# A decoder layer on eight cores: key units in two halves, down projection with the activations held

## The chip, the cores and the metric

One Trainium2 chip (trn2), 8 cores. Each core computes 64 of the 512 tokens; the cores exchange nothing. The metric is device time in microseconds (us) of the slowest core.

## What is computed

A hybrid decoder layer with d_model 1024: two token mixers side by side (dilated window attention with three groups of 8 heads of 64, and a gated linear recurrence, HGRN2, with 4 heads of 128), merged by gates, and then a gated ConvFFN (2816 hidden). Cut to what matters here:

```python
h = rms_norm(x, pre_mix_norm)
attn_cols, hg_cols, gate_cols = split(h @ w_in)
y_attn = attention_branch(attn_cols, rel_bias)          # K, Q, V of groups 0, 1, 2
y_hgrn = hgrn2_branch(hg_cols, lb, norm_w)              # F, I, HQ, OG
merged = g0 * (y_attn @ w_branch_attn) + g1 * (y_hgrn @ w_branch_hgrn)
x = x + rms_norm(merged @ w_out, post_mix_norm)
h = rms_norm(x, pre_ffn_norm)
u = h @ w_up                                            # causal conv of width 3, bias
x = x + rms_norm((gelu(gate) * val) @ w_down, post_ffn_norm)
```

## The kernel before

Everything is float32 and written by hand, engine by engine, with semaphores. All weights come as one stream of 75 units of 1 MB (128 partitions x 2048), listed in UNITS; unit n is loaded by SyncE (load, L460) in that order into a slot (5 slots in a ring at first, 19 at the end, as other tiles are done with), and each load waits until the unit that held its slot is done. TensorE takes the units in the same order.

Two kinds of unit matter:

- Units over the past (F, I, K1, K2, K0, V0, in past_unit) serve all 512 tokens, or the last 194 (K0, V0). They are computed in three fp32r passes (function three, L940 to L942) on weights split in two: ScalarE writes the high part w_hi (L534, two slots) and VectorE the low part w_lo (L655), both a unit ahead by the table SPLIT_AT, at the top of the step of the unit that runs, in front of all that the engine reads in that step. A past unit has two parts, each into a PSUM bank of its own; a part of K1 or K2 is 24 matmuls of 512 columns.
- Query units (HQ, OG, G, Q1, Q2, Q0, BH, BA, WO, U, in query_unit) serve 66 tokens: the weights are the stationary operand in tiles of 64 columns, the 66 tokens stream past. A unit is 32 float32 matmuls (L1107), alternately on the two halves of the array's columns; the profile shows 64 records, since each float32 matmul runs as two. Two units (i even, i odd) make one result bank.

Result banks 0 to 2 are used in turn (FILLS, plan_banks); before a part starts, TensorE waits until VectorE (or ScalarE, for I and V0) has read the part that had the bank. VectorE and ScalarE run through the units in order, one step a unit, and the side work hangs at steps by name: KT_AFTER (transposes of the keys of the recurrence, copied to kdT by ScalarE), STATE_AFTER, INTRA_AFTER, OUT_AFTER (recurrence_out, which signals o_done), ONORM_AFTER, O_DIAG (VectorE writes rs_diag), YH_AFTER (TensorE waits for rs_diag, broadcasts it by one matmul, L1266, and VectorE writes yh), SCORES_AFTER (three groups of scores). SyncE waits for o_done before it loads unit AFTER_OUT, and at AFTER_OUT + 2 it first loads x_tok (2 MB, L480). Six later units wait for the last value unit (AFTER_PAST).

In the last part 22 up units (U) and 11 down units (D) alternate, two U and one D, D two pairs late. A down unit (down_unit, L1120) is 32 matmuls with the weights stationary in tiles of 128 x 64 and the 64 activations of a_raw streaming; it leaves y by feature in two banks. The tail squares y on ScalarE (L637, L640), copies it on VectorE, turns it by token with eight transposes (L1294), sums the squares with eight matmuls (L1131), takes the root on GpSimd (L496) and writes the output in two halves of 64 x 512 (L932), each stored when it is ready.

```python
UNITS = [("F", 0), ("F", 1), ("I", 0), ("G", 0), ("G", 1), ("G", 2), ("G", 3), ("I", 1), ("HQ", 0), ("HQ", 1), ("G", 4), ("G", 5),
         ("K1", 0), ("G", 6), ("G", 7), ("OG", 0), ("OG", 1), ("K1", 1), ("Q1", 0), ("Q1", 1), ("K2", 0), ("Q2", 0), ("Q2", 1),
         ("K2", 1), ("Q0", 0), ("Q0", 1), ("K0", 0), ("K0", 1), ("BH", 0), ("V0", 0), ("V0", 1), ("BH", 1)]
```

Of the kernel before, what the change touches and what calls it, by code (L numbers as in the profile page):

```python
# [22 lines left out]
F32 = mybir.dt.float32  # L23
# [74 lines left out]
def plan_banks():  # L100

    banks, ring = [], list(range(FIRST_BANKS))
    for q, (n, i) in enumerate(FILLS):
        if q < FIRST_BANKS:
            b = q
        else:
            b = next(r for r in ring if r < FILL_BANKS)
        if b in ring:
            ring.remove(b)
        ring.append(b)  # L110
        banks.append(b)
# [30 lines left out]
AFTER_OUT, AFTER_SCORES, AFTER_PAST, AFTER_NEAR, AFTER_TURNS, AFTER_PV = 26, 34, 38, 44, 45, 50  # L142
# [19 lines left out]
def slot_plan(base, extra, once, skip=None):  # L162
    slots, before, uses = [], [], []
    ring, last, count = list(range(base)), {}, {}
    for n in range(N_UNITS):
# [5 lines left out]
        if n not in once:  # L171
# [14 lines left out]
            AT["K2", 1]: ("K0", 0), AT["Q0", 0]: ("K0", 1), AT["K0", 1]: ("V0", 0), AT["BH", 0]: ("V0", 1)}  # L186
# [37 lines left out]
def build(nc, A):  # L224
    ctx = ExitStack()
    with ctx:
# [63 lines left out]
        x2_tok = place("x2_tok", [OWN, DM], F32, table_at)  # L290
        out_sb = place("out_sb", [OWN, DM], F32, table_at + 4 * KB)
# [1108 lines left out]
```

## Time and profile before

| | us |
|---|---|
| three runs, median | 380.43 |
| lowest, highest | 378.28, 382.37 |
| profiled execution | 381.05 |
| its span on the slowest core (6) | 379.2 |
| spans of the 8 cores | 366.8 to 379.2 |
| TensorE busy | 321.6 (85%) |
| VectorE, ScalarE, GpSimd busy | 165.1, 77.8, 16.1 |
| HBM read | 85.74 MB |

The profile is of one execution, on its slowest core. 1.85 us of the execution lie around the span. PE is TensorE's matmuls, PEld its weight loads, which overlap them; a record's duration there includes its way through the array, so the pace of a run of records is read from the starts. "issue" is time in which an engine waited for nothing that the profile shows.

### The profile page before, as it was taken

How to read it: one execution, taken by the hardware profiler on the slowest of the kernel's cores; microseconds unless marked ns; L12 is line 12 of the kernel's file. 1: busy time of each engine (PE TensorE's matmuls, PEld its weight loads, DVE VectorE, ACT ScalarE, POOL GpSimd, SP SyncE). 2: the span in 40 equal slices, each digit the busy share in tenths (PEclk: the TensorE clock that was granted, in tenths of full speed). 3: DMA queues.
4: the chain of work that ended last, by engine and by line, in shares of the span. 5: the costliest groups of instructions: out<-in, count | busy, mean ns of one | idle time of the engine just before them, and what ended most of it. 6: DMA issues, size and time to landing. Idle time of an engine off the chain costs nothing.

```text
span 379.2 us, 11509 instructions; the slowest of 8 cores (366.8 to 379.2 us)
## 1 busy us (share of the span) xinstructions
PE 321.6 (85%) x5290; PEld 290.7 (77%) x5290; DVE 165.1 (44%) x300; ACT 77.8 (21%) x127; POOL 16.1 (4%) x28
## 2 busy tenths in 40 slices
PE   6999996988956999999799799987686668669994
PEld 2688896977846888988699789977566668669993
DVE  4493999012004429244467632232143541235454
ACT  4652330033020202022022732220000220000110
POOL 0011026000000000010000000010000000000000
PEclk9999699998985999999899899998969898898999
DMA  7999309999063435399949069999999999960001
GB/s 175 299 331 330 140 4 253 263 280 288 4 245 128 185 111 223 102 316 322 371 163 378 18 207 315 331 334 319 354 328 348 344 328 349 340 283 3 3 5 30
DMA packets 14113, 86.77 MB, mean 229 GB/s; under 512 B 1792, under 2 KB 1920, under 8 KB 4592
## 3 DMA queue, kind: packets, MB, share of 16 engines
q1 hardware_dynamic: 13088, 83.52, 65.0%
q0 software_dynamic: 832, 2.40, 3.1%
q8 instruction: 42, 0.69, 0.8%
q10 hardware_dynamic: 144, 0.11, 0.1%
q14 instruction: 7, 0.06, 0.1%
HBM read 85.74 MB, written 0.28 MB: 227 GB/s over the span
## 4 chain that ended last, share of the span: by engine, by line
PE 76%; issue 10%; DMA 5%; DVE 5%; ACT 2%; SPq 0%; DVEq 0%; ACTq 0%
PE ps L1107 26%; PE ps L940 9%; PE ps L942 9%; PE ps L941 9%; PE ps L1120 6%; DMA raw<-in_stream 5%; PE ps L1058 5%; PE ps L1003 3%; PE ps L1067 3%; PE ps L1161 1%; PE ps L1223 1%; DVE w_lo L655 1%; ACT w_hi L534 1%; PE ps L1131 1%; PE ps L1184 1%
## 5 line engine op out<-in xcount | busy, mean ns | idle before, releaser
L1107 PE MATMUL ps<-h,raw 128*64 128x66 f32 x1408 | 49.8, 234 | 14.2 <-issue 13.0
L1107 PEld LDWEIGHTS ps<-h,raw 128*64 128x64 f32 x1408 | 47.8, 149 | 15.3 <-issue 15.2
L1107 PE MATMUL ps<-xq,raw 128*64 128x66 f32 x1152 | 41.9, 238 | 12.2 <-issue 12.2
L1107 PEld LDWEIGHTS ps<-xq,raw 128*64 128x64 f32 x1152 | 39.8, 152 | 14.6 <-issue 14.3
L940 PE MATMUL ps<-xw_hi,w_hi 128*128 128x512 f32 (+1 forms) x128 | 48.1, 376 | 0.0
L941 PE MATMUL ps<-xw_lo,w_hi 128*128 128x512 f32 (+1 forms) x128 | 46.9, 367 | 0.0
L942 PE MATMUL ps<-xw_hi,w_lo 128*128 128x512 f32 (+1 forms) x128 | 46.9, 367 | 0.0
L655 DVE TENSOR_TENSOR w_lo<-raw,w_hi 128x2048 fp32r<-128x2048 f32 x10 | 22.9, 2292 | 41.5 <-ACT w_hi L534 41.3
L534 ACT ACTIVATE w_hi<-raw 128x2048 fp32r<-128x2048 f32 x10 | 19.1, 1914 | 77.0 <-DMA raw<-in_stream 45.0
L940 PE MATMUL ps<-w_hi,xw_hi 128*128 128x256 f32 (+1 forms) x96 | 29.1, 303 | 0.9 <-DVE HF L749 0.9
L1120 PE MATMUL ps<-a_raw,raw 128*64 128x64 f32 x704 | 25.2, 233 | 5.1 <-issue 4.3
L941 PE MATMUL ps<-w_lo,xw_hi 128*128 128x256 f32 (+1 forms) x96 | 28.4, 296 | 0.0
L942 PE MATMUL ps<-w_hi,xw_lo 128*128 128x256 f32 (+1 forms) x96 | 28.4, 296 | 0.0
L1120 PEld LDWEIGHTS ps<-a_raw,raw 128*64 128x64 f32 x704 | 24.1, 148 | 5.6 <-issue 5.6
L940 PEld LDWEIGHTS ps<-xw_hi,w_hi 128*128 128x128 f32 x128 | 24.9, 194 | 4.5 <-issue 0.6
L941 PEld LDWEIGHTS ps<-xw_lo,w_hi 128*128 128x128 f32 x128 | 25.0, 195 | 3.9 <-issue 0.2
L942 PEld LDWEIGHTS ps<-xw_hi,w_lo 128*128 128x128 f32 x128 | 24.9, 194 | 3.9
L940 PEld LDWEIGHTS ps<-w_hi,xw_hi 128*128 128x128 f32 (+1 forms) x96 | 19.1, 199 | 1.7 <-DVE w_lo L655 1.4
L633 ACT ACTIVATE ge<-cv,par 128x64 f32<-128x64 f32 x22 | 7.7, 348 | 61.5 <-DVE cv L916 61.0
L941 PEld LDWEIGHTS ps<-w_lo,xw_hi 128*128 128x128 f32 (+1 forms) x96 | 19.0, 198 | 0.0
L942 PEld LDWEIGHTS ps<-w_hi,xw_lo 128*128 128x128 f32 (+1 forms) x96 | 18.9, 196 | 0.0
L1058 PE MATMUL ps<-PT,x_tok 128*128 128x136 f32 x128 | 18.1, 287 | 0.8 <-DVE PT L837 0.8
(176 smaller groups left out, 372.8 us busy)
## 6 DMA issues: line engine op xcount, KB each, us to landing
raw<-in_stream SPq DMA_DIRECT2D x73, 1024.0 KB, 15.2
x_raw<-in_xT SPq DMA_DIRECT2D x8, 256.0 KB, 7.6
x_tok<-in_xt SPq DMA_DIRECT2D x1, 2048.0 KB, 16.4
raw<-in_stream SPq DMA_DIRECT2D x4, 256.0 KB, 7.7
raw<-in_stream SPq DMA_DIRECT2D x2, 512.0 KB, 9.0
table<-lines_scratch POOLq DMA_DIRECT2D x8, 128.0 KB, 19.4
table<-lines_scratch POOLq DMA_DIRECT2D x4, 194.0 KB, 11.7
con<-in_consts SPq DMA_DIRECT2D x1, 305.5 KB, 10.4
```

What stands on the lines that cost most here:

```text
L534: tell(act.activation(w_hi[HI[n]][:, :], raw[SLOT[n]][:, :], ACT.Copy), hi_done)
L633: ins = act.activation(ge[u % 2][:, j, :], cv[u % 2][:, j, :], ACT.Gelu, bias=conv[:, 3, 4 * u + j:4 * u + j + 1])
L655: tell(dve.tensor_tensor(w_lo[SLOT[n]][:, :], raw[SLOT[n]][:, :], w_hi[HI[n]][:, :].bitcast(F32), ALU.subtract), lo_done)
L940: pe.matmul(dst, w[0], m[0], start=first and i == 0, stop=False)
L941: pe.matmul(dst, w[0], m[1], start=False, stop=False)
L942: ins = pe.matmul(dst, w[1], m[0], start=False, stop=last and i == len(pairs) - 1)
L1003: pe.matmul(ps[:, 7, :], ones[:, :], qpad[0][:, :, :, :].rearrange("p t r j -> p (t r j)"), start=True, stop=True)
L1058: ins = pe.matmul(z_half(m, r // 2)[:, r % 2, :, :], x_tok[:, r, P * tile:P * (tile + 1)], PT12[:, g, :, r, :], start=True, stop=True)
L1067: ins = pe.matmul(head_values(h), raw[SLOT[n]][:, at + HD * h:at + HD * (h + 1)], z[m % 2][:, h, :, :], start=m == 0 and h < 2, stop=False ...
L1107: ins = pe.matmul(per_query(bank_of(*FILLS[q]), 4)[HD * (t % 2):HD * (t % 2) + HD, t // 2, :], raw[SLOT[n]][:, at:at + HD], src[:, first + ...
L1120: ins = pe.matmul(y_tiles(half)[HD * (t % 2):HD * (t % 2) + HD, t // 2, :], raw[SLOT[n]][:, at:at + HD], a_raw[i % 3][:, f, :], start=i == ...
L1131: ins = pe.matmul(ps[0:rows, bank, 0:2], squares[:, t, :], ones[:, 0:2], start=first and t == tiles[0], stop=last and t == tiles[-1])
```

## The change

Three edits.

1. The order of the units is another one, and in seven past units (I0, I1, K10, K11, K20, K21 and the first K0) the query unit that follows runs between the two parts. ORDER, PLACE and done count the parts in that order, and FILLS follows it. The side work hangs at other steps, and AFTER_OUT is 25 and not 26.
2. A down unit has the activations stationary (128 x 64 of a_raw) and streams 512 columns of weights, 4 matmuls a unit; the output features 0 to 511 go to partitions 0 to 63 of bank 6 and the features 512 to 1023 to partitions 64 to 127 of the same bank. So y stands by token.
3. The tail works on 128 x 512: one Square with the sum along the row, one matmul with a 0/1 matrix (both) that adds the two halves' sums, one root, one product with the norm weights, one output pass, then both stores. x2 is turned by matmuls with the identity into the same two halves.

```diff
-UNITS = [("F", 0), ("F", 1), ("I", 0), ("G", 0), ("G", 1), ("G", 2), ("G", 3), ("I", 1), ("HQ", 0), ("HQ", 1), ("G", 4), ("G", 5),
-         ("K1", 0), ("G", 6), ("G", 7), ("OG", 0), ("OG", 1), ("K1", 1), ("Q1", 0), ("Q1", 1), ("K2", 0), ("Q2", 0), ("Q2", 1),
-         ("K2", 1), ("Q0", 0), ("Q0", 1), ("K0", 0), ("K0", 1), ("BH", 0), ("V0", 0), ("V0", 1), ("BH", 1)]
+UNITS = [("F", 0), ("F", 1), ("I", 0), ("G", 0), ("G", 1), ("I", 1), ("HQ", 0), ("HQ", 1), ("G", 2), ("G", 3), ("K1", 0), ("G", 4),
+         ("G", 5), ("K1", 1), ("G", 6), ("G", 7), ("K2", 0), ("Q1", 0), ("Q1", 1), ("K2", 1), ("OG", 0), ("OG", 1), ("Q2", 0), ("Q2", 1),
+         ("K0", 0), ("Q0", 0), ("Q0", 1), ("K0", 1), ("BH", 0), ("V0", 0), ("V0", 1), ("BH", 1)]
...
+WITH_QUERY = [AT[u] for u in (("I", 0), ("I", 1), ("K1", 0), ("K1", 1), ("K2", 0), ("K2", 1), ("K0", 0))]
...
+ORDER = []
+for _n in range(N_UNITS):
+    if _n - 1 in WITH_QUERY:
+        continue
+    ORDER += [(_n, 0), (_n + 1, 0), (_n, 1)] if _n in WITH_QUERY else [(_n, _i) for _i in range(parts_of(_n))]
+PLACE = {u: at for at, u in enumerate(ORDER)}
...
-AFTER_OUT, AFTER_SCORES, AFTER_PAST, AFTER_NEAR, AFTER_TURNS, AFTER_PV = 26, 34, 38, 44, 45, 50
+AFTER_OUT, AFTER_SCORES, AFTER_PAST, AFTER_NEAR, AFTER_TURNS, AFTER_PV = 25, 34, 38, 44, 45, 50
...
-            AT["K2", 1]: ("K0", 0), AT["Q0", 0]: ("K0", 1), AT["K0", 1]: ("V0", 0), AT["BH", 0]: ("V0", 1)}
+            AT["K2", 1]: ("K0", 0), AT["Q2", 0]: ("K0", 1), AT["Q0", 1]: ("V0", 0), AT["BH", 0]: ("V0", 1)}
...
-KT_AFTER = {AT["I", 1] + t: t for t in range(4)}
-STATE_AFTER, INTRA_AFTER, OUT_AFTER = AT["K1", 1], AT["Q1", 0], AT["K2", 0]
-ONORM_AFTER, O_DIAG, YH_AFTER = AT["Q2", 0], AT["Q2", 1], AT["K2", 1]
-SCORES_AFTER = {AT["Q0", 1]: 1, AT["K0", 0]: 2, AT["BH", 0]: 0}
+KT_AFTER = {AT["I", 1]: 0, AT["HQ", 1]: 1, AT["G", 2]: 2, AT["G", 3]: 3}
+STATE_AFTER, INTRA_AFTER, OUT_AFTER = AT["K1", 1], AT["Q1", 1], AT["K2", 1]
+ONORM_AFTER, O_DIAG, YH_AFTER = AT["OG", 1], AT["Q2", 0], AT["Q2", 1]
+SCORES_AFTER = {AT["K0", 0]: 1, AT["Q0", 1]: 2, AT["BH", 0]: 0}
...
+            sp.wait_ge(out_ready, 1)
             for half in range(2):
-                sp.wait_ge(out_ready, half + 1)
-                cols = slice(512 * half, 512 * half + 512)
-                sp.dma_start(A["out"][:, cols], out_sb[:, cols]).then_inc(out_stored, 16)
+                sp.dma_start(A["out"][:, 512 * half:512 * half + 512], out_sb[OWN * half:OWN * (half + 1), :]).then_inc(out_stored, 16)
...
-            act.wait_ge(half_done, 1)
-            tell(act.activation(y_sq[:, 0, :, :], y_tiles(0), ACT.Square), y_squared)
-            act.wait_ge(half_done, 2)
-            act.wait_ge(y_kept, 2)
-            tell(act.activation(y_sq[:, 1, :, :], y_tiles(1), ACT.Square), y_squared)
+            act.wait_ge(unit_done, done(AT["D", PAIRS - 1]))
+            act.wait_ge(y_zero, 1)
+            tell(act.activation(y_sq[:, :], ps[:, 6, :], ACT.Square, accum_out=y_ss[:, 0:1]), y_squared)
...
             dve.wait_ge(y_squared, 1)
-            tell(dve.tensor_copy(y[:, 0, :, :], y_tiles(0)), y_kept)
...
+            run(dve.tensor_tensor(m_y[:, :], ps[:, 6, :], w_ffn[:, :], ALU.mult))
             dve.wait_ge(y_sums, 1)
-            root(ps[0:OWN, 3, 0:1], DM, OWN)
-            run(dve.tensor_tensor(m_y[:, 512:], ps[0:OWN, 5, :], w_ffn[:, 512:], ALU.mult))
+            root(ps[:, 5, 0:1], DM, P)
             dve.wait_ge(rstd_ready, roots[0])
             dve.wait_ge(x2_kept, 1)
...
+            tell(dve.scalar_tensor_tensor(out_sb[:, :], m_y[:, :], rs[:, 0:1], x2_tok[:, :], ALU.mult, ALU.add), out_ready)
...
                 for j in range(parts_of(n)):
+                    if j == 1 and n in WITH_QUERY:
+                        query_unit(n + 1, *UNITS[n + 1])
                     bank = bank_of(n, j)
...
                 pe.wait_ge(a_ready, 2 * i + 2)
-                for half in range(2):
-                    for f in range(2):
-                        for t in range(8):
-                            at = 1024 * f + 512 * half + HD * t
-                            ins = pe.matmul(y_tiles(half)[HD * (t % 2):HD * (t % 2) + HD, t // 2, :], raw[SLOT[n]][:, at:at + HD],
-                                            a_raw[i % 3][:, f, :], start=i == 0 and f == 0 and t < 2, stop=False, skip_group_check=True)
...
+                for f in range(2):
+                    for half in range(2):
+                        at = 1024 * f + 512 * half
+                        ins = pe.matmul(ps[OWN * half:OWN * (half + 1), 6, :], a_raw[i % 3][:, f, :], raw[SLOT[n]][:, at:at + 512],
+                                        start=i == 0 and f == 0, stop=False, skip_group_check=True)
+                ins.then_inc(unit_done, 1)
...
                 if n == X2_TURN:
                     for t in range(KC):
-                        ins = pe.transpose(ps[0:OWN, 3 + t // 4, P * (t % 4):P * (t % 4) + P], x2[:, t, HALO:], ident)
+                        ins = pe.matmul(ps[OWN * (t // 4):OWN * (t // 4 + 1), 3, P * (t % 4):P * (t % 4) + P], x2[:, t, HALO:], ident,
+                                        start=True, stop=True)
...
+            pe.wait_ge(y_squared, 1)
+            pe.matmul(ps[:, 5, 0:2], c("both"), y_ss[:, :], start=True, stop=True).then_inc(y_sums, 1)
```

SyncE's loads around x_tok, before. raw5 is the slot of K0's first unit, raw6 that of its second:

```order
L460 DMA raw1_50<-in_stream 128x2048 [waits unit_done]
L460 DMA raw2_51<-in_stream 128x2048 [waits unit_done]
L460 DMA raw5_54<-in_stream 128x2048 [waits o_done]
L460 DMA raw6_55<-in_stream 128x2048
L480 DMA x_tok_115<-in_xt 128x4096
L460 DMA raw3_52<-in_stream 128x2048 [waits unit_done]
```

And now. raw1 is the slot of K0's first unit here, raw5 and raw6 those of Q0's two, and raw2, behind x_tok, that of K0's second:

```order
L466 DMA raw0_49<-in_stream 128x2048 [waits unit_done]
L466 DMA raw1_50<-in_stream 128x2048 [waits unit_done]
L466 DMA raw5_54<-in_stream 128x2048 [waits o_done]
L466 DMA raw6_55<-in_stream 128x2048
L486 DMA x_tok_115<-in_xt 128x4096
L466 DMA raw2_51<-in_stream 128x2048 [waits unit_done]
```

Both K0 units stood ahead of x_tok; now one stands ahead of o_done and the other behind x_tok.

VectorE from the output norm of the recurrence on, before (o_raw is the recurrence's output, rs_diag what TensorE broadcasts, w_lo the low part of a coming unit's weights):

```order
L814 TENSOR_SCALAR o_raw_171<-ps,par_137 128x264 [waits var_ready]
L793 TENSOR_TENSOR qpad2_124<-ps,rstd_b_142 128x16x16 [waits unit_done,o_copied]
L794 TENSOR_TENSOR qpad2_124<-ps,rstd_b_142 128x4x2 [waits dve_step]
L823 TENSOR_TENSOR rs_diag_158<-con_138,rs_162 66x264 [waits rstd_ready,fill_read_dve]
L825 TENSOR_TENSOR sl_148<-sl_148,o_raw_171 128x264 [waits o_diag]
L655 TENSOR_TENSOR w_lo5_73<-raw5_54,w_hi1_88 128x2048 [waits hi_done,dve_step]
```

And now, where the split of raw2 is that of K0's second unit:

```order
L658 TENSOR_TENSOR w_lo1_69<-raw1_50,w_hi1_88 128x2048 [waits hi_done,intra_ready]
L758 TENSOR_TENSOR K2_95<-ps,rstd_b_142 128x512 [waits unit_done,lo_done]
L758 TENSOR_TENSOR K2_95<-ps,rstd_b_142 128x512 [waits unit_done,fill_read_dve]
L722 TENSOR_TENSOR sl_148<-ps,half_b_145 128x264 [waits unit_done,fill_read_dve]
L724 SCALAR_TENSOR_TENSOR sl_148<-th_155,sl_148 128x264 [waits silu_tanh,fill_read_dve]
L816 TENSOR_SCALAR var_160<-ps 66x4 [waits o_sum_done,dve_step]
L818 TENSOR_SCALAR o_raw_171<-ps,par_137 128x264 [waits var_ready]
L658 TENSOR_TENSOR w_lo2_70<-raw2_51,w_hi0_87 128x2048 [waits hi_done,o_copied]
L827 TENSOR_TENSOR rs_diag_157<-con_138,rs_162 66x264 [waits rstd_ready,lo_done]
```

A split of weights stood behind rs_diag; now one stands between o_raw and rs_diag.

TensorE in the last part, before: two up units and a down unit, and the first row of the next.

```order
L1107 MATMUL ps<-h2_107,raw1_50 64x66 [waits h2_ready,fill_read_dve,landed1]
L1107 MATMUL ps<-h2_107,raw1_50 64x66 x31
L1107 MATMUL ps<-h2_107,raw2_51 64x66 [waits h2_ready,landed2]
L1107 MATMUL ps<-h2_107,raw2_51 64x66 x31
L1120 MATMUL ps<-a_raw1_134,raw17_66 64x64 [waits a_ready,landed17]
L1120 MATMUL ps<-a_raw1_134,raw17_66 64x64 x31
```

And now a down unit with the up units behind it:

```order
L1118 MATMUL ps<-raw17_66,a_raw1_135 64x512 [waits a_ready,landed17]
L1118 MATMUL ps<-raw17_66,a_raw1_135 64x512 x3
L1106 MATMUL ps<-h2_107,raw18_67 64x66 [waits h2_ready,fill_read_dve,landed18]
L1106 MATMUL ps<-h2_107,raw18_67 64x66 x31
L1106 MATMUL ps<-h2_107,raw6_55 64x66 [waits h2_ready,landed6]
```

A down unit is 4 rows' worth of matmuls where it was 32; the up units are as they were.

## Rows read from the trace of the kernel before

**Rows 1.** The page: TensorE's busy time and records, and DMA in 40 slices.
```profile
PE 321.6 (85%) x5290; PEld 290.7 (77%) x5290; DVE 165.1 (44%) x300; ACT 77.8 (21%) x127; POOL 16.1 (4%) x28
...
DMA  7999309999063435399949069999999999960001
```
**Rows 2.** TensorE's waits: who waited for whom, total, times, longest.
```profile
PE ps L1107 <- issue: 29.5, 13, 7.8
PE ps L1120 <- issue: 4.3, 2, 2.8
...
PE ps L1148 <- ACT kdT L600: 2.4, 1, 2.4
```
**Rows 3.** Chain of waits from 293: start, us, what, times.
```profile
293.03 3.95 PE ps L1107 x127
296.99 2.92 issue
...
303.20 2.02 PE ps L1120 x64
...
306.03 0.52 issue
...
337.60 1.97 issue
```
**Rows 4.** The page: instruction queue (packets, MB, share); issue and landing of x_tok.
```profile
q8 instruction: 42, 0.69, 0.8%
...
x_tok<-in_xt SPq DMA_DIRECT2D x1, 2048.0 KB, 16.4
```
**Rows 5.** Chain of waits from 341: down unit, two up units, down unit.
```profile
341.58 2.86 PE ps L1120 x64
344.44 3.74 PE ps L1107 x128
348.18 1.86 PE ps L1120 x64
```
**Rows 6.** Windows: length, busy us (count) per engine, granted clock, DMA share, GB/s.
```profile
159.50:199.00 39.50, 36.78 (x541) 33.46 (x540) 18.90 (x23) 6.14 (x4) 1.04 (x1) 0.92 0.86 296
254.00:338.50 84.50, 60.00 (x1540) 56.42 (x1541) 27.16 (x68) 8.06 (x18) 1.50 (x3) 0.88 0.99 342
```
**Rows 7.** Chain of waits: first matmul of a key unit; broadcast of rs_diag.
```profile
123.17 0.43 PE ps L940
...
176.77 0.45 PE ps L1266 x2
```
**Rows 8.** Timeline of the tail: last down unit, root on GpSimd, output passes.
```profile
369.49 2.09 PE L1120 MATMUL ps<-a_raw,raw 128*64 128x64 f32 x64 [0.77 <-DVE a_raw L905]
...
374.40 0.54 POOL L496 TENSOR_TENSOR rs<-var,minus_half 64x1 f32<-64x1 f32 x1 [85.92 <-DVE var L650]
375.07 1.52 DVE L932 SCALAR_TENSOR_TENSOR out_sb<-m_y,rs,x_tok 64x512 f32<-64x512 f32 x2
```
**Rows 9.** Timeline behind the recurrence output: next query unit, load of x_tok.
```profile
159.46 3.61 PE L1107 MATMUL ps<-xq,raw 128*64 128x66 f32 x64
...
160.41 0.43 SPq L480 DMA_DIRECT2D x_tok<-in_xt  x1
```
**Rows 10.** Timeline of the first key units: TensorE, ScalarE's and VectorE's splits.
```profile
50.44 2.29 DVE L655 TENSOR_TENSOR w_lo<-raw,w_hi 128x2048 fp32r<-128x2048 f32 x1
...
65.38 1.04 PE L1107 MATMUL ps<-xq,raw 128*64 128x66 f32 x27 [3.12 <-issue]
...
94.16 0.50 PE L940 MATMUL ps<-xw_hi,w_hi 128*128 128x512 f32 x1
...
105.27 3.96 PE L1107 MATMUL ps<-xq,raw 128*64 128x66 f32 x128
...
111.49 1.91 ACT L534 ACTIVATE w_hi<-raw 128x2048 fp32r<-128x2048 f32 x1 [16.20 <-DMA raw<-in_stream]
...
116.98 6.19 PE L1107 MATMUL ps<-xq,raw 128*64 128x66 f32 x128 [7.76 <-issue]
```

More of the change, by code:

```diff
@@ L85, in parts_of, with closes @@
     return 2 if name in PAST and name != "V0" else 1
-def done(n, i=None):
-    return sum(parts_of(m) for m in range(n)) + (parts_of(n) if i is None else i + 1)
-FILLS = [(n, i) for n, (name, u) in enumerate(UNITS) if name != "D" and name not in VALUES and not (name in HALVES and u % 2 == 0)
-         for i in range(parts_of(n))]
+ORDER = []
[4 more added lines that the diff above has]
+PLACE = {u: at for at, u in enumerate(ORDER)}
+def done(n, i=None):
+    return PLACE[n, parts_of(n) - 1 if i is None else i] + 1
+def closes(n):
+    name, i = UNITS[n]
+    return n + 1 if name in HALVES and name != "WO" and i % 2 == 0 else AT["WO", i | 1] if name == "WO" else n
+FILLS = []
+for _n, _i in ORDER:
+    if UNITS[_n][0] != "D" and UNITS[_n][0] not in VALUES and (closes(_n), _i) not in FILLS:
+        FILLS.append((closes(_n), _i))
 FILL_BANKS = 3
@@ L102, in plan_banks @@
     banks, ring = [], list(range(FIRST_BANKS))
[L103 to L109, printed above, removed]
+    for q in range(len(FILLS)):
+        b = q if q < FIRST_BANKS else next(r for r in ring if r < FILL_BANKS)
+        ring.remove(b)
         ring.append(b)
@@ L135, in read @@
 def read(q):
-    return sum(reader(i) == reader(q) for i in range(q + 1))
+    return sum(reader(p) == reader(q) for p in range(len(FILLS)) if FILLS[p] <= FILLS[q])
 BASE_SLOTS = 5
-AFTER_OUT, AFTER_SCORES, AFTER_PAST, AFTER_NEAR, AFTER_TURNS, AFTER_PV = 26, 34, 38, 44, 45, 50
+AFTER_OUT, AFTER_SCORES, AFTER_PAST, AFTER_NEAR, AFTER_TURNS, AFTER_PV = 25, 34, 38, 44, 45, 50
 EXTRA_SLOTS = {AFTER_OUT: 5, AFTER_OUT + 1: 6, AFTER_SCORES: 7, AFTER_SCORES + 1: 8}
@@ L217 @@
 _at = 0
-for _n, _w in (("ident", P), ("keys", KEYS), ("halo", 1), ("causal", CH)):
+for _n, _w in (("ident", P), ("keys", KEYS), ("halo", 1), ("causal", CH), ("both", P)):
     CON[_n] = (_at, _w)
@@ L626, in _ @@
                     act.wait_ge(x2_turned, 1)
-                    run(act.activation(x2_tok[:, 0:512], ps[0:OWN, 3, :], ACT.Copy))
-                    tell(act.activation(x2_tok[:, 512:], ps[0:OWN, 4, :], ACT.Copy), x2_kept)
+                    tell(act.activation(x2_tok[:, :], ps[:, 3, :], ACT.Copy), x2_kept)
                 if n in UP_AFTER:
@@ L657, in _ @@
             run(dve.memset(zero[:, :], 0.0))
+            tell(dve.memset(y_ss[:, :], 0.0), y_zero)
             tell(dve.memset(ones[:, :], 1.0), ones_ready)
@@ L880, in _ @@
                     dve.wait_ge(rstd_ready, roots[0])
-                    tell(dve.tensor_scalar(rs_diag[:, 0, :], ident[0:QN, 0:QN], rs[:, 0:1], None, ALU.mult), norm_diag)
+                    tell(dve.tensor_scalar(rs_diag[:, 0, :], ident[0:QN, 0:QN], rs[0:QN, 0:1], None, ALU.mult), norm_diag)
                     dve.wait_ge(norm_rows, 1)
@@ L1247, in _ @@
                     down_unit(n, i)
-                else:
+                elif n - 1 not in WITH_QUERY:
                     query_unit(n, name, i)
```

56 lines of the change are left out of this document (16 added, 40 removed).

## The prediction

> **What bounds the kernel now.** I read the page's busy shares and slices first [rows 1]. The reader is to see that no engine is full: TensorE is busy 85% of the span, the DMA engines are at 9 for long runs of slices and at 0 to 4 in others, and they are nearly idle in the last four slices, where TensorE still works without a gap [rows 5]. So the bound changes from stage to stage, and I went on by stage.
>
> The waits of TensorE [rows 2] name one large class, "issue": 29.5 us in 13 waits at the query form of matmul (L1107) and 4.3 us in 2 at the down projection (L1120). The chain of waits shows what it is [rows 3]. In the stage where the stream of weights saturates the DMA engines, TensorE runs 127 matmul records (each with a weight load, so about 256 instructions with the waits), stops 0.5 to 3 us, and goes on. From 299.91 (296.99 + 2.92) to 339.57 (337.60 + 1.97) there are six such blocks: 39.66 / 6 = 6.6 us for each, whether the work in it took 3.9 us or, with the slower transposes, 6.1 (gap then 0.52). The queue table has the cause: 42 instruction transfers of 0.69 MB [rows 4], 16.4 KB each, which is 256 instructions of 64 bytes; TensorE has 2 x 5290 = 10580 instructions [rows 1], 41 such blocks. While data saturates the engines a block comes every 6.6 us; where the DMA engines idle, no gap is seen [rows 5].
>
> The windows [rows 6] give the cost: from 254.0 to 338.5 TensorE is busy 60.0 of 84.5 us at a DMA share of 0.99. The stream ends there, and TensorE still has work of its own until 371.58 (369.49 + 2.09 [rows 8]). So the last 115 us are bound first by instruction fetch beside the weight stream and then by TensorE's own pace, never by the arrival of weights: at 338.5 every weight has landed.
>
> **Down projection.** A down unit was 32 matmuls, 64 records and 64 weight loads; it becomes 4 matmuls, 8 records and 8 loads: 16 instructions for 128. Its stream of columns is the same in sum. Price of a wide record: the 66x264 broadcast took 0.45 us for two records [rows 7], 0.225 per 264 columns, so 0.436 for 512. Two column halves of the array do stream side by side now: 64 records of 64 columns take 1.86 us [rows 5], 0.029 each, against 0.055 that one would take by the same row. The order of the records is then half 0, half 0, half 1, half 1; they start in order, so the second record of one half runs beside the first of the other. A lone unit costs 5 x 0.436 = 2.18 us, a further one directly behind it 4 x 0.436 = 1.74. So with its fetches free, a down unit alone gets 0.3 us slower; what it saves is fetches. Bounds for the unit: 1.74 (perfect) and 8 x 0.436 = 3.49 (no overlap).
>
> Sum for this part. Up to D0 (303.2) nothing changes. From 299.91 to the end of the stream are 38.6 us, 5.84 blocks of 6.61 us, 1495 instructions; 54 + 32 of them belong to the rest of the up unit and to the transposes, so 1409 are left, at 128 + 128 + 16 = 272 for two up units and a down unit: 5.2 groups (before: four in 38.4 us, D0 at 303.20 to D4 at 341.58 [rows 3, 5]). Their work, 3.74 + 2.18 = 5.9 us, is under the 7.0 us of their fetches. Left over are 2.8 groups and three down units: 2.8 x 5.92 = 16.6; 2.18 + 2 x 1.74 = 5.7; and the wait for the last gated activations: D10 starts at 369.49 [rows 8], 4.5 us behind the last up unit, less 3.9 for the two units in between, 0.6. The last down unit ends at 338.5 + 22.9 = 361.4, against 371.6: **-10.2 us**.
>
> The Trainium skill, in "Runtime: NRT & Kernel Launch", section "Instruction fetch mechanics", says that instructions come in 16 KiB blocks of 256 while the current block runs, and that crossing a boundary is mostly hidden. The block size agrees with rows 4; "mostly hidden" does not hold beside this stream, by rows 3. If it held, and the gaps were the stream's own doing, the second rival below is what follows.
>
> **Tail.** Between the last down record (371.58) and the output stores lie the copies, transposes and sums; the second half of the output was ready at 375.07 + 1.52 = 376.59 [rows 8]. New chain: Square with its sum 0.15 + 0.59 + 0.2 (the accumulator read), product with the norm weights 0.75 at most, beside it one tiny matmul, then 0.15 of VectorE, the root on GpSimd (0.54 + 0.1), and one output pass 0.75 in place of two: about 3.5 us after the last record, against 5.0. Both stores are then issued back to back, where the first went out 0.75 earlier; I take 0.4 for that. **-1.1 us** (0 to -2). The two-sided turn of x2 is 16 short records for 8 and hidden in a fetch gap.
>
> **The new order of the middle, before the recurrence output (o_done).** It ends at 159.46 [rows 9]. Removed: the 7.76 us wait at 109.23, where VectorE could not read the first key unit before the split of the next key unit's weights, whose data landed at 111.5 [rows 10]; that unit is now three places behind it and not five. With it goes the slow clock behind the wait: 6.19 us for 128 records that took 3.96 before it, 2.2. Then the 2.4 us wait for kdT [rows 2], the fetch gaps before the first key unit (3.1 at 62 [rows 10], 1.3 more), which halves of long fp32r matmuls now separate, and 1.4 of slow clock behind them. Sum 18.2. Added before that point: a whole second K2 unit, 105.27 - 94.16 = 11.1, less an output gate unit, 2.0 (3.96 / 2 [rows 10]): 9.1. Further: the second half of the first I unit needs the bank of F1, which VectorE reads only behind the split that ends at 52.7 (50.44 + 2.29 [rows 10]), while TensorE, with half of I0 and G0 in front, would be there some 2.0 earlier; later landing of the first key unit, 1; a fetch gap in the run HQ1, G2, G3, 2; and six more changes from query to key form, each with a first matmul of 0.43 [rows 7] where one takes 0.23 in the mean of a key unit (11.1 / 48): 1.2. Sum 15.3. o_done comes about 3 us earlier (bounds 0 and 7).
>
> **The same, after o_done.** Here a stall comes in. The weights of the second K0 unit now stand in the stream behind x_tok; before, both K0 units stood ahead of it. On o_done SyncE issues two units, x_tok and then this one. x_tok landed 16.4 us after its issue at 160.41 with two units ahead of it [rows 4, 9]; one more megabyte at that rate is 3.1. So K0's second half lands at o_done + 0.9 + 16.4 + 3.1 = 20.4. Both ScalarE (in order) and VectorE (in order) meet its split at Q2,0: 1.92 + 2.29 us [rows 10], and only behind the split does VectorE write rs_diag (0.43), for which TensorE waits before K0. That is o_done + 25.3, while TensorE has done all ahead of it by about o_done + 13. Behind it stand the rank-one broadcast (0.45) and the same units as now, K0, Q0, K0 and three score groups, for which I take what they took, from 176.77 + 0.45 [rows 7] to 159.5 + 39.5 [rows 6], 21.8 us, a fetch gap and a slow clock in it; the new idle time brings a slow clock too. K0 ends at o_done + 47.5; before, 39.5 later [rows 6]: **+8 us** (bounds: -7.5 if nothing waits there, +11).
>
> Net of the middle: -3 + 8 = **+5**. All later loads wait for the last value unit, so the end of the stream moves with it and the parts above stay as they are.
>
> **Sum.** 381.05 (the profiled execution) + 5 - 10.2 - 1.1 = 374.8. The median of the runs shown is 0.6 below that execution: 374.2 us.
>
> **Rivals.** (1) Slower: the wide records of the two halves do not stream side by side. Then a down unit is 3.49, a group 7.23, 4.9 groups fit before 338.5, and 3.1 x 7.23 + 3 x 3.49 = 32.9 us remain: the part saves 0.2 and the sum is 384.8, 384.2 by the median. It decides from about 2.9 us a unit on. For it: the trace has no wide record on half the columns. Against: the 0.029 us of the narrow ones. (2) The gaps are not fetches: they stay, each lone unit costs 0.3 more, 2.6 in all, and the sum is 387.6, 387.0. Against: the regular 127 records and 6.6 us. (3) The new stall does not bite, because the second K0 unit lands in time: the middle is -3 - 7.5 = -10.5, and the time 358.7. Against: the order of the stream and its rate. (4) The early part gains nothing, as the halves pay for banks and later landings: 4 more, 378.
>
> **How the numbers follow.** Forecast case 0.62, rival 1 0.10, rival 2 0.06, rival 3 0.08, rival 4 0.14. The range 364 to 384.5 takes in the forecast with the bounds of its early part and tail, rivals 1 and 4, and the near side of 3. About 1% is what a measurement of this kernel can tell from none, so faster means under 376.6: three quarters of the forecast case, rival 3 and a third of rival 4, 0.61, rounded to 0.62; slower is over 384.2: rival 2, half of 1, and a little of 4, 0.12; the rest, 0.26, is within.
>
> **What would show it.** TensorE idle some 12 us before the first K0 unit, ended by VectorE's rs_diag, itself late from the split of the second K0 unit; no 7.8 us gap behind the first key unit; down units of 8 records in 2.2 us; gaps at fewer places after 300, four to five fewer instruction transfers; the last down unit some 23 us behind the end of the stream. A down unit of 3.5 us, or gaps as many as now, or no idle time at K0, would make the prediction wrong.

## The result, and the profile after

The changed kernel takes 1.0062 of the time of the kernel before, interval [1.0037, 1.0087]: medians 383.34 us (20 runs) against 381.41 us (20 runs). The ratios of this document compare only executions in the chip's faster state (in the slower one the cores of one die show a lower granted clock and take some per cent longer), while medians are over all executions, so the two need not agree. The forecast was 374.2, faster by 1.6% than the 380.43 of the runs it started from; the time came out 0.6% slower, which is inside the range and on the other side of the kernel before. The profiled execution took 381.64 us, its span (core 3) is 378.7 us. From here all times of the kernel after are of that core.

The page, TensorE's busy time and the DMA share in 40 slices, then the instruction queue and the load of x_tok:

```profile
PE 317.8 (84%) x4660; PEld 275.7 (73%) x4660; DVE 162.0 (43%) x297; ACT 77.2 (20%) x126; POOL 16.5 (4%) x29
...
DMA  7999503999345326699449905999999999998001
...
q8 instruction: 36, 0.59, 0.7%
...
x_tok<-in_xt SPq DMA_DIRECT2D x1, 2048.0 KB, 17.1
```

Against [rows 1, 4]: 630 records and six instruction transfers fewer; but TensorE is hardly less busy, and the span is 0.5 us shorter. TensorE's waits:

```profile
PE ps L1106 <- issue: 21.3, 11, 3.2
PE ps L1261 <- DVE rs_diag L827: 11.2, 1, 11.2
PE ps L937 <- DVE HF L753: 4.0, 2, 2.7
PE ps L938 <- issue: 4.0, 1, 4.0
```

The 7.8 us wait of [rows 2] is gone (the longest "issue" at L1106 is 3.2), the wait for kdT is gone, and there is a new wait of 11.2 us, for rs_diag. The waits for HF (VectorE reading the sums of an F unit out of its banks) grew from 0.9 to 4.0 us; the longer of them, 2.7, is the one for the bank of F1 that the prediction put at 2.0. The reader should follow the chain of waits through it (start, us, what, times):

```profile
158.06 19.46 DMA raw<-in_stream
177.59 1.92 ACT w_hi L540
179.60 2.30 DVE w_lo L658
181.93 0.44 DVE rs_diag L827
182.41 1.25 PE ps L1261 x2
...
188.18 2.02 PE ps L1106 x64
...
193.06 1.09 PE ps L1203 x64
194.14 2.02 PE ps L1106 x64
196.16 1.08 PE ps L1203 x64
...
197.87 4.01 issue
```

The load of the second K0 unit, issued at 158.06, lands at 177.5, ScalarE and VectorE split it, VectorE writes rs_diag, and only then, at 182.41, can TensorE broadcast it and start the first K0 unit. At 197.87, inside the second K0 unit, the chain stops again for 4.01 us, and the profile shows nothing that it waited for. Windows of that stretch (length, busy us and count of each engine, granted clock, DMA share, GB/s):

```profile
156.70:171.00 14.30, 10.75 (x200) 10.54 (x200) 5.94 (x7) 2.73 (x3) 1.04 (x1) 0.64 0.97 301
171.00:182.40 11.40, 0.20 (x8) 0.06 (x2) 2.73 (x3) 1.91 (x1) 0.00 (x0) 0.62 0.97 306
182.40:188.20 5.80, 5.79 (x28) 5.48 (x30) 1.64 (x4) 0.00 (x0) 0.00 (x0) 0.57 0.51 203
...
197.30:201.90 4.60, 0.59 (x5) 0.42 (x5) 4.43 (x5) 0.00 (x0) 0.00 (x0) 0.91 1.03 326
201.90:209.90 8.00, 8.00 (x46) 7.90 (x48) 1.60 (x3) 0.00 (x0) 0.00 (x0) 0.62 0.98 301
```

Between 182.4 and 188.2 TensorE is busy throughout and does little more than half of what it could: the granted clock is 0.57, mostly at the lower level (1.2 GHz). It falls to 0.62 again behind the gap at 197.87. The second K0 unit ends at 209.9.

The down part, timeline of TensorE at the end of the stream:

```profile
342.60 1.94 PE L1118 MATMUL ps<-raw,a_raw 128*64 128x512 f32 x8
344.32 1.27 PE L1106 MATMUL ps<-h,raw 128*64 128x66 f32 x37
346.42 2.85 PE L1106 MATMUL ps<-h,raw 128*64 128x66 f32 x90 [0.83 <-issue]
349.05 0.59 PE L1118 MATMUL ps<-raw,a_raw 128*64 128x512 f32 x1
...
354.50 0.59 PE L1118 MATMUL ps<-raw,a_raw 128*64 128x512 f32 x1
...
370.18 1.94 PE L1118 MATMUL ps<-raw,a_raw 128*64 128x512 f32 x8 [1.07 <-DVE a_raw L909]
```

A down unit is 8 records in 1.94 to 2.1 us, and the unit behind it starts after 1.72 (342.60 to 344.32): the halves do run side by side (8 x 0.436 would be 3.5). A group of two up units and a down unit takes 5.45 us once the stream is over (349.05 to 354.50), and 6.87 beside it (314.68 to 349.05 are five groups). Tail, timeline of GpSimd and VectorE, one output pass where [rows 8] has two:

```profile
373.99 0.55 POOL L501 TENSOR_TENSOR rs<-var,minus_half 128x1 f32<-128x1 f32 x1 [74.55 <-DVE var L653]
374.63 0.75 DVE L929 SCALAR_TENSOR_TENSOR out_sb<-m_y,rs,x_tok 128x512 f32<-128x512 f32 x1 [0.72 <-POOL rs L501]
```

From the last down record (370.18 + 1.94) to the output (375.38) are 3.3 us, before 5.0.

### The profile page after: what moved, and what is told of

It is laid out like the page before. It is cut to its first block, busy times and chain, and to the rows that moved or that the text cites. A ratio compares the mean times of both kernels' runs of the same rounds, so it can differ in the third digit from the quotient of the medians.

```text
span 378.7 us, 10242 instructions; the slowest of 8 cores (370.0 to 378.7 us)
## 1 busy us (share of the span) xinstructions
PE 317.8 (84%) x4660; PEld 275.7 (73%) x4660; DVE 162.0 (43%) x297; ACT 77.2 (20%) x126; POOL 16.5 (4%) x29
## 4 chain that ended last, share of the span: by engine, by line
PE 53%; issue 25%; DMA 8%; DVE 8%; SPq 3%; ACT 2%; POOLq 0%; POOL 0%; DVEq 0%; ACTq 0%
PE ps L1106 13%; PE ps L937 9%; PE ps L938 8%; PE ps L939 8%; DMA raw<-in_stream 8%; PE ps L1057 5%; PE ps L1066 3%; DVE w_lo L658 2%; SPq L475 1%; PE ps L1156 1%; PE ps L1218 1%; SPq L472 1%; ACT w_hi L540 1%; PE ps L1179 1%; PE ps L1126 1%
## 5 line engine op out<-in xcount | busy, mean ns | idle before, releaser
L1106 PEld LDWEIGHTS ps<-h,raw 128*64 128x64 f32 x1408 | 47.7, 144 | 18.6 <-issue 18.4
L1106 PE MATMUL ps<-h,raw 128*64 128x66 f32 x1408 | 48.6, 229 | 14.2 <-issue 13.0
L938 PE MATMUL ps<-xw_lo,w_hi 128*128 128x512 f32 (+1 forms) x128 | 48.7, 380 | 4.3 <-issue 4.3
L937 PE MATMUL ps<-xw_hi,w_hi 128*128 128x512 f32 (+1 forms) x128 | 50.5, 394 | 0.2 <-DVE w_lo L671 0.2
L939 PE MATMUL ps<-xw_hi,w_lo 128*128 128x512 f32 (+1 forms) x128 | 48.5, 379 | 0.0
L1106 PE MATMUL ps<-xq,raw 128*64 128x66 f32 x1152 | 40.8, 233 | 4.2 <-issue 4.2
L1106 PEld LDWEIGHTS ps<-xq,raw 128*64 128x64 f32 x1152 | 38.2, 147 | 7.8 <-issue 7.2
L938 PEld LDWEIGHTS ps<-xw_lo,w_hi 128*128 128x128 f32 x128 | 26.5, 207 | 8.2 <-issue 4.7
L937 PE MATMUL ps<-w_hi,xw_hi 128*128 128x256 f32 (+1 forms) x96 | 29.1, 304 | 2.8 <-DVE HF L753 2.8
L937 PEld LDWEIGHTS ps<-xw_hi,w_hi 128*128 128x128 f32 x128 | 26.5, 207 | 5.1 <-DVE w_lo L671 0.6
L939 PEld LDWEIGHTS ps<-xw_hi,w_lo 128*128 128x128 f32 x128 | 26.5, 207 | 3.9
L1118 PE MATMUL ps<-raw,a_raw 128*64 128x512 f32 x88 | 22.1, 602 | 1.1 <-DVE a_raw L909 1.1
L1057 PEld LDWEIGHTS ps<-PT,x_tok 128*128 128x128 f32 x128 | 15.6, 188 | 1.8 <-DVE PT L841 1.0
## 6 DMA issues: line engine op xcount, KB each, us to landing
raw<-in_stream SPq DMA_DIRECT2D x2, 512.0 KB, 11.5
table<-lines_scratch POOLq DMA_DIRECT2D x8, 128.0 KB, 12.9
```

Of the source, the lines that this page charges most:

```text
L937: pe.matmul(dst, w[0], m[0], start=first and i == 0, stop=False)
L938: pe.matmul(dst, w[0], m[1], start=False, stop=False)
L939: ins = pe.matmul(dst, w[1], m[0], start=False, stop=last and i == len(pairs) - 1)
L1057: ins = pe.matmul(z_half(m, r // 2)[:, r % 2, :, :], x_tok[:, r, P * tile:P * (tile + 1)], PT12[:, g, :, r, :], start=True, stop=True)
L1106: ins = pe.matmul(per_query(bank_of(*FILLS[q]), 4)[HD * (t % 2):HD * (t % 2) + HD, t // 2, :], raw[SLOT[n]][:, at:at + HD], src[:, first + ...
L1118: ins = pe.matmul(ps[OWN * half:OWN * (half + 1), 6, :], a_raw[i % 3][:, f, :], raw[SLOT[n]][:, at:at + 512], start=i == 0 and f == 0, sto ...
```

## The experiments

All ratios are to the kernel before, run on the same chip. "Stretch" below is the time from the start of the rs_diag broadcast to the start of the third group of scores, a mean over the eight cores: it holds both K0 units, the Q0 units and two groups of scores. It is 24.5 us in the kernel before (21.6 to 25.9) and 27.9 after (25.5 to 31.6).

### Each half of the change alone

d_only: the tables of order (units, splits, steps) of the kernel before, with the new down units and tail.

```diff
-WITH_QUERY = [AT[u] for u in (("I", 0), ("I", 1), ("K1", 0), ("K1", 1), ("K2", 0), ("K2", 1), ("K0", 0))]
+WITH_QUERY = []
-SPLIT_AT = {... AT["K2", 1]: ("K0", 0), AT["Q2", 0]: ("K0", 1), AT["Q0", 1]: ("V0", 0), ...}
+SPLIT_AT = {... AT["K2", 1]: ("K0", 0), AT["Q0", 0]: ("K0", 1), AT["K0", 1]: ("V0", 0), ...}
```

> The kernel before with the new down projection and the new tail alone (old order of units). Theory (the down units save instruction fetches, the middle loses about 11 us against the kernel before): 10.2 + 1.1 us less than before, about 370 us, with the last value unit at the same time as before (219 us) and five gaps fewer in TensorE behind 300 us. Rival (the down units save nothing by themselves, the two kernels differ little everywhere): within 3 us of before, 379 to 384 us.

Measured: 0.9735 [0.9673, 0.9796], which rests on two executions, 371.33 and 372.03. 36 instruction transfers.

mid_only: the new order with the old down units and tail.

> The kernel after with the old down projection and the old tail (the new order of units alone). Theory: the last value unit ends 11 us later than before (230 us) and all behind it is as before: about 392 us. Rival (the new order costs little, and the down units are what brings nothing): 381 to 385 us.

Measured: 1.0243 [1.0179, 1.0306]. Waits of 10.5 to 13.5 us for rs_diag on all eight cores, stretch 28.4.

So the down part and the tail gain 2.65%, 10.1 us, and the order of the middle loses 2.4%, 9.3 us. The sum of the two is -0.2%, and by their intervals it can't be told from the +0.6% of both together. The small result is two large ones against each other.

### What makes the wait for rs_diag

xtok_late: x_tok is issued one unit later, so that K0's second unit stands ahead of it in the stream.

```diff
-                if n == AFTER_OUT + 2:
+                if n == AFTER_OUT + 3:
```

> The kernel after with x_tok loaded one unit later, behind the second K0 unit. Theory (that unit lands late because 2 MB of x_tok stand ahead of it): it lands 6 to 7 us sooner, TensorE's wait for rs_diag falls from 11.2 to 4 to 5 us, and the kernel takes 6 to 9 us less than the kernel after, about 375 us. Rival (it lands late for another reason, such as the rate of the stream after a pause): wait and time as in the kernel after, 383 us.

Measured: 0.9821 [0.9779, 0.9864], median 375.17. The unit is split from 167.38 on (177.59 in the kernel after), and the wait shrinks to 4.7 us on the profiled core (3.7 to 6.1 on the eight).

split_late: the second K0 unit is split one step later, behind rs_diag.

```diff
-            ... AT["Q2", 0]: ("K0", 1), ...
+            ... AT["K0", 0]: ("K0", 1), ...
```

> The kernel after with the split of the second K0 unit's weights at step K0,0 in place of Q2,0, so that rs_diag stands ahead of it on VectorE. Theory (the order on VectorE is what holds TensorE): no wait for rs_diag over 1 us, the first K0 unit starts at about 172 and not at 183 us, the second starts when its split is ready or TensorE is free, about 184, and the kernel takes 13 to 19 us less than the kernel after, about 366 us. Rival (the late landing itself is what costs, TensorE only waits at the next place): 3 us less or none, 380 to 383 us.

Measured: 0.9693 [0.9643, 0.9742], median 369.94. Timeline of TensorE, then of ScalarE, two views of the same core:

```profile
169.54 0.71 PE L1261 MATMUL ps<-rs_diag,ones 66*128 66x264 f32 x2
```

```profile
176.44 1.91 ACT L540 ACTIVATE w_hi<-raw 128x2048 fp32r<-128x2048 f32 x1 [11.42 <-DMA raw<-in_stream]
```

The weights land 21.3 us behind o_done (155.12 here), where it was 20.9 in the kernel after, yet TensorE goes on at 169.54, and on none of the eight cores does it wait for rs_diag: what stopped it was a split in front of rs_diag in VectorE's order, for a unit that it did not need yet. The stretch is 26.4.

This kernel is also the test of the new order with its mistake taken out. Against d_only, which has the old order and the same down part, it is 0.9693 to 0.9735: nothing that the intervals can tell. So the 2.4% that the order lost was the place of one split; with that moved, the new order is shown neither better nor worse than the old one.

both_late: both edits.

> Both single changes together: x_tok issued one unit later, so that the second K0 unit lands earlier, and that unit split one step later (at the first K0 unit instead of the second Q2 unit). Theory (with the split moved, nothing waits for the landing any more but the second K0 unit's own matmuls, and these come late enough): little beyond the later split alone, 366 to 370 where that one was 369.9; no wait for rs_diag, and the second K0 unit's weights split some 7 us earlier than in that run. Rival (the landing still sets TensorE's pace behind the first K0 unit): a gain of its own of 3 us or more, 363 to 366.

Measured: 0.9725 [0.9672, 0.9778], stretch 26.2. The theory holds, and the rival, a gain of 3 us or more (under 0.9615), lies outside the interval: the earlier landing adds nothing that can be told to the later split.

### What the idle time costs behind it

warm_gate: matmuls of ones, whose sums nobody reads, where TensorE stands idle.

```diff
+                    pe.wait_ge(states_ready, 2)
+                    keep_warm(9, 4)
                     pe.wait_ge(o_diag, 1)
```

> The kernel after, with 9 matmuls of ones into a free bank put where TensorE stands idle ahead of the first K0 unit, so that only the idle time changes and nothing waits for them. Their sums are read by nobody. Theory (the slow granted clock behind the 11.2 us of idle time, 0.57 in 182.4 to 188.2, is what made the units there longer than the 21.8 us of the prediction): the clock stands at 1.00 behind the wait, the stretch from the wait's end to the end of the second K0 unit shrinks from 27.5 us by 2.5 to 3.5, and the time falls to about 380 on the scale on which the kernel before is 381.4. Rival (the fetch of instructions beside the stream holds TensorE there, so that a faster clock only brings the next gap sooner): the stretch shrinks by under 1 us, a gap in it grows by as much, and the time stays at 383.

Measured: 1.0039 [1.0005, 1.0074], stretch 28.8. My theory failed in its numbers: the stretch did not shrink. The rival's sign, a clock of 1.00 with no gain from it, did not show either, as the timeline and the windows of TensorE say:

```profile
169.11 7.99 PE L993 MATMUL ps<-con,ones 128*128 128x512 f32 x18
181.77 1.25 PE L1263 MATMUL ps<-rs_diag,ones 66*128 66x264 f32 x2 [4.67 <-DVE rs_diag L827]
```

```profile
171.00:182.40 11.40, 6.73 (x17) 2.93 (x16) 3.33 (x4) 1.91 (x1) 0.00 (x0) 0.95 0.99 345
182.40:188.20 5.80, 5.80 (x30) 5.53 (x30) 1.03 (x4) 0.00 (x0) 0.00 (x0) 0.50 0.29 121
```

The clock was full during the added matmuls and fell to 0.50 behind the 4.67 us that they left. On the eight cores it is 0.50 to 0.72 in the 6 us from the broadcast on. The run had not removed what it was to remove; the next one does, with 13 matmuls in place of 9.

> The kernel after, with 13 matmuls of ones in place of the 9 of the run before it, 26 records of 0.444 us, 11.5 us: from about 169.1 to 180.6, up to or past the moment at which VectorE's rs_diag lets the first K0 unit go (176.9 to 181.8 by core in that run). On the cores where rs_diag comes first they delay the unit by as much. The idle time ahead of the unit is then under 1.5 us on every core. Theory (any idle time of some us ahead of the unit brings the slow clock, so the 9 matmuls, which left 2.7 to 4.7 us, could not show its price): the clock stays at 1.00 behind the wait, and the stretch from the wait's end to the third group of scores falls from 27.9 us (mean of the cores of the kernel after; 28.8 with the 9) to about 26.3, where the kernel with the later split, which has no wait there, stands; time 381 to 383. Rival (the stretch is long for its own fetches alone): 28 us as before, time 384 to 386.

Measured: 0.9956 [0.9908, 1.0005], stretch 26.2. Timeline and windows:

```profile
168.45 11.43 PE L993 MATMUL ps<-con,ones 128*128 128x512 f32 x26
180.71 0.71 PE L1263 MATMUL ps<-rs_diag,ones 66*128 66x264 f32 x2 [0.84 <-DVE rs_diag L827]
...
184.01 2.09 PE L1106 MATMUL ps<-xq,raw 128*64 128x66 f32 x64
...
188.89 1.16 PE L1203 MATMUL ps<-K,qpad 64*32 64x128 f32 x64
```

```profile
180.70:186.50 5.80, 5.79 (x94) 5.55 (x95) 2.02 (x5) 0.00 (x0) 0.00 (x0) 1.00 0.49 199
```

The broadcast and the first half of the first K0 unit take 3.3 us (180.71 to 184.01), where they took 5.7 (182.41 to 188.11); so the 5.8 us of the window now reach through the query unit behind them and hold 94 records and not 28 to 30. The clock is 1.00, on all eight cores. The stretch falls by 1.7 us, the time by 1.1%, 4 us (the intervals of the two kernels do not meet, with three executions behind that of warm_full); the rival falls. The gain in time is larger than that of the stretch and than I expected (381 to 383), and what makes the rest was not looked for.

The clock costs more than 1.7 us at its place: from the broadcast to the first scores it takes 8.1 to 8.2 us on every core here and in split_late, and 10.6 to 12.8, 11.4 in the mean, in the kernel after. Of these 3.2 us the rest of the stretch gives 1.5 back.

The stretch stands at 26.2, near the two kernels that have no wait there (26.4 and 26.2), and 1.7 us above the kernel before: that is what the new order costs there, the wait and the slow clock behind it taken away. Of that, 0.7 (warm_full) to 1.4 us (split_late) are longer "issue" gaps: in the stretch they add up to 2.65 us a core in the kernel before, 3.3 in warm_full and 4.0 in split_late.

### Whether the gain of the down unit is fetches

d_tiny and d_wide are d_only with more work in each down unit, into a free bank: 28 matmuls of one column (112 instructions) or 2 of 512 columns (8 instructions).

```diff
                 ins.then_inc(unit_done, 1)
+                for _ in range(28):
+                    pe.matmul(ps[0:1, 7, 0:1], ones[:, 0:1], ones[:, 0:1], start=True, stop=True)
```

```diff
                 ins.then_inc(unit_done, 1)
+                keep_warm(2, 7)
```

> The order of the kernel before with the new down units and tail (0.9735 of the kernel before by itself), and in each down unit 28 more matmuls of one column by one row into a free bank, 112 instructions, so that a down unit has 128 instructions as before and hardly more work. Their sums are read by nobody. Theory (the gain of the new down unit is fetches): instruction transfers go from 36 back to about 42, the gaps in the loaded stretch come back, each group of two up units and a down unit takes about 9.9 us there instead of 7.0, and the time rises to 376 to 381. Rival (the gaps are the stream's own, and the gain is the side by side work of the halves): the time is 371 to 373, the twelve units' one-column matmuls costing their execution time and no more.

> The same order and new down units and tail, and in each down unit 2 more matmuls of 512 columns into a free bank, 16 instructions at most and about 1.7 us of work. Their sums are read by nobody. Theory (while the stream runs the fetches are the bound and TensorE has time left in each group): the additions are hidden in the gaps of the loaded stretch and cost 1.7 us for each of the about six down units behind it, 8 to 11 us in all, with 36 or 37 instruction transfers. Rival (the work of TensorE is the bound throughout): 12 units by 1.7 us, 20 us more, about 391.

Measured: d_tiny 1.0227 [1.0187, 1.0268] and 41 transfers, d_wide 1.0136 [1.0098, 1.0175] and 37. Timeline of TensorE in d_tiny beside the stream:

```profile
309.08 1.89 PE L1118 MATMUL ps<-raw,a_raw 128*64 128x512 f32 x8
310.89 1.78 PE L1122 MATMUL ps<-ones 128*1 128x1 f32 x56
312.61 2.61 PE L1106 MATMUL ps<-h,raw 128*64 128x66 f32 x81
318.93 2.38 PE L1106 MATMUL ps<-h,raw 128*64 128x66 f32 x46 [3.72 <-issue]
...
334.09 6.80 PE L1106 MATMUL ps<-h,raw 128*64 128x66 f32 x128
```

And in d_wide:

```profile
313.23 1.89 PE L1118 MATMUL ps<-raw,a_raw 128*64 128x512 f32 x8
315.05 1.99 PE L993 MATMUL ps<-con,ones 128*128 128x512 f32 x4
316.96 3.96 PE L1106 MATMUL ps<-h,raw 128*64 128x66 f32 x128
320.75 1.89 PE L1118 MATMUL ps<-raw,a_raw 128*64 128x512 f32 x8
```

Against the 0.9735 of d_only, d_tiny is some 19 us longer and d_wide some 15. Groups of two up units and a down unit, in us from one down unit's start to another's, beside the stream a mean over three to five groups:

```
kernel    instructions  group after the stream  group beside it
before    384           5.6 (1.86 + 3.74)       9.6
d_only    272           5.45                    6.54
d_wide    280           7.52                    7.52
d_tiny    384           7.07                    9.97
```

d_wide has more work in a group than d_tiny and is 2.4 us shorter beside the stream; from 307.53 to the end it has no gap at all. With 384 instructions in a group the gaps are back, and the time of a group is near that of the kernel before (one of d_tiny's four holds 2.8 us of slow clock, the 6.80 row, 0.7 of the mean). So beside the stream a group costs its work or its fetches, whichever is longer, and the fetches come at 6.2 to 6.7 us for 256 instructions. The rival of d_tiny (the gaps are the stream's own) falls, and so does that of d_wide (TensorE's work is the bound throughout, 20 us more): in d_only the same group takes 1.1 us more beside the stream than after it. Both of my times were too low (376 to 381 for d_tiny, which took 388; 8 to 11 us for the additions of d_wide): I had priced the one-column matmuls at next to nothing, and 56 records of them took 1.54 us; I had put six groups of d_wide under the cover of the stream, and of its 1.98 us only the 0.98 beyond a group of d_only shows there, but it shows in each of those groups too.

The Trainium skill, "Runtime: NRT & Kernel Launch", section "Instruction fetch mechanics", has crossing a block's boundary as mostly hidden. The trace agrees where the DMA engines idle or where a block holds over 6.8 us of work (d_wide: 7.52 x 256/280 = 6.9), and not for the 5.6 us groups of the kernel before.

### Further along

splits_late: split_late, and the first K0 unit is split at the second output gate unit.

```diff
-            AT["K2", 1]: ("K0", 0), ...
+            AT["OG", 1]: ("K0", 0), ...
```

> The later split of the second K0 unit (0.9693 of the kernel before by itself, 369.9 us) and the split of the first one moved too, from the second K2 unit to the second output gate unit, so that VectorE reads K2,1's sums and the output gate before it meets a split whose weights land only then. Theory (VectorE's split at 159.5 to 161.8 is what holds K2,1's read, and through it the second Q2 unit, the 1.2 + 2.5 us of idle time of TensorE and the slow clock behind it, 6.6 us for 128 records against 3.9): all of it goes, rs_diag is there about 3 us earlier, and the time is 364 to 367. Rival (the 2.5 us gap is a fetch beside the stream and stays): the time is 369 to 370. Second rival (the first K0 unit's split is now the last thing ahead of it, so that the wait comes back there): TensorE waits for w_lo before the first K0 unit, 370 or more.

Measured: 0.9644 [0.9520, 0.9768], which can't tell it from split_late. In the trace the 2.5 us gap behind the output norm is gone on seven of eight cores (0.6 on the other; on all eight in all_late below), so it was no fetch, as the first rival had it, but VectorE's order again, although the profile calls it "issue"; rs_diag's broadcast comes at 161.7 to 168.1 (166.1 to 169.7 in split_late). TensorE now waits 1.0 to 3.6 us for rs_diag instead. And on five cores a wait of 1.0 to 3.3 us for the second K0 unit comes in behind it, on one of them:

```profile
181.84 0.33 PE L937 MATMUL ps<-xw_hi,w_hi 128*128 128x194 f32 x1 [3.22 <-DVE K L755]
```

all_late: the same with x_tok one unit later.

> All three moves together: the first K0 unit split at the second output gate unit, the second K0 unit at the first K0 unit, and x_tok issued one unit later. With the first split moved alone the wait came back as one for the second K0 unit's sums and weights (1.0 to 3.3 us behind the first score groups on five of eight cores), since the units reach it some 3 us sooner than its weights land. Theory (that landing takes over, and x_tok one unit later brings it 7 to 10 us sooner, as it did in the run of that change alone): the waits behind the second K0 unit's split go, rs_diag comes at 162 to 168, and the ratio is 0.955 to 0.965, 363 to 367 us. Rival (the fetches beside the stream are what is left, so that neither move adds to the later split): 0.968 to 0.973, as the later split and both changes had.

Measured: 0.9644 [0.9603, 0.9685], median 368.06 against 382.27. Those waits are gone (three cores wait 0.5 to 1.2 us for a query unit's sums). It has the lowest ratio of the kernels, with splits_late, 3.6% under the kernel before and some 4% under the kernel after; the interval touches that of both_late (0.9672 at its lower end), so the last step's own gain, about 0.8%, is not settled. Against d_only (0.9735) the whole new order, with its splits and x_tok in better places, is worth about 0.9%, with intervals that overlap by 0.001. The stretch is 29.1, 2.7 more than in split_late. The "issue" gaps in it are the same (4.1 us a core, there 4.0); 1.6 of the 2.7 lie between the broadcast and the first scores, on the five cores on which TensorE waited 2.1 to 3.5 us for rs_diag: it takes them 9.8 to 11.4 us, at a granted clock of 0.52 to 0.72 in the first 6, and 8.2 the three that waited 1.1 to 1.3, at 1.00. So the slow clock comes back behind five of these shorter waits.

## Why the prediction was wrong

**The step that failed** is the term for the units behind the new wait: "the same units as now ... for which I take what they took ... 21.8 us". With the broadcast's 0.45 that is 22.3 us from the wait's end to the end of the second K0 unit; it took 27.5 (182.41 to 209.9). So K0 ended 53.2 us behind o_done and not 47.5, the middle cost +11.0 us (the last value unit ends at 229.96, before at 219.0) and not +5, and a forecast of 374.8 for the profiled execution became 381.6. The difference of 5.2 us can be read off the core's rows: the 24 records of fp32r and the broadcast at about half clock, 2.4 (5.7 for the 3.3 of warm_full); the "issue" gap of 4.0 where the kernel before had 2.7, 1.3; and behind that gap 8.0 us at a clock of 0.62, where the kernel before had 7.2 us at 0.76, another 1.3. The two rows of the kernel before, timeline and windows:

```profile
184.81 0.44 PE L1208 MATMUL ps<-K,qpad 64*32 64x128 f32 x11 [2.72 <-issue]
```

```profile
185.20:192.40 7.20, 7.20 (x61) 7.10 (x61) 2.96 (x4) 0.00 (x0) 0.00 (x0) 0.76 0.56 232
```

The DMA engines were full in the gap (share 1.03), as in the fetch gaps of the down part, but no run shows that this one is a fetch; its cause stays open. I wrote that "the new idle time brings a slow clock too" and gave it no price. Over eight cores the term is 3.4 us too low (27.9 against 24.5): 1.7 is the clock, net of what comes back later, by warm_full, and 1.7 is the order itself, by split_late, both_late and warm_full alike. A further 1.1 us of the execution lies outside the span (2.9 us around it, before 1.85); it has no cause on record.

**The wait itself** was right, in its cause and size. o_done at 156.7 (156.5 forecast), so that the early part of the middle gained 2.8 for my 3, and two of its terms can be seen in rows (the wait for HF 2.7 for 2.0, one "issue" gap of 2.6 for 2); TensorE let go at o_done + 25.7 (25.3); the second K0 unit was there 20.9 behind o_done (20.4); idle 11.2 us (12). xtok_late and split_late show the mechanism: each takes away one link of it, and most or all of the wait goes.

**The down part** was right in its mechanism: 36 transfers, where "four to five fewer" should have been six; units of 1.94 to 2.1 us for 2.18; groups of 6.87 beside the stream for 7.0, and of 5.45 after it for 5.92. The part from the last value unit to the end gained 11.5 us in the trace and 10.1 by d_only against a forecast of 11.3. Rival 1 (the halves do not run side by side) and rival 2 (no fetches) both fell, the second by d_tiny and d_wide.

**The tail** took 3.3 us for 3.5.

**The rivals and bounds.** Rival 3 (the wait does not bite) and rival 4 (the early part gains nothing) are false too. The bound of +11 for the term after o_done was no bound: it came to +13.7 (53.2 against 39.5), because it was made without the slow clock and without a larger "issue" gap. The case in which the wait brings both should have been a rival with its own price, since the forecast was the difference of +5 and -11.3 us, and 6 us in one of them decides the sign. The chance of "faster" was added up wrong too: its three parts (0.465, 0.08, 0.047) make 0.59, not 0.61.

## What to carry to other kernels

An engine that runs in order makes a wait out of any work placed ahead of a small result that others need; look for such an item (here a 2.3 us split for a later unit, in front of a 0.43 us one) before blaming the transfer that it waits for. A new idle stretch on TensorE (here of 10.8 to 12.9 us, and of 2.7 to 6.1 in other runs) cost its own length and then some us at the lower clock, so price the units behind it from rows at that level. A gap that the profile calls "issue" need not be a fetch: test it. And where instructions are fetched beside a saturated stream, fewer and wider matmuls pay by the instruction, not by the column: a block of 256 with less work than its fetch leaves the engine idle.

## What was not expected of the hardware

The clock fell behind a pause of 2.7 to 4.7 us on all eight cores although 8.0 us of dense matmuls stood ahead of it (warm_gate), and with 0 to 1.4 us of pause it fell on none (warm_full). The Trainium skill, "TensorE: Matmul & The Clock Gate", section "What's actually happening", says that the clock is granted by how busy the engine has been recently. These runs agree: 8 us of full activity did not carry over a pause of that length.

A matmul of one column into one partition is not free: 56 records took 1.54 us, 0.028 each, with as many weight loads, about what a record of 66 columns takes (3.96 / 128 = 0.031). Eight records of 512 columns, alternating by pairs between the two column halves of the array, took 1.94 us, against 3.5 if they had run one behind the other.
